# Strassen down projection with weight sums by accumulating transfers, in one fp32 encoder layer

## The edit

The down projection becomes one Strassen level (7 products in place of 8) over four inner parts of the 5632, of 3, 3, 3 and 2 chunk units. A part has 7 products, each on two column pairs, and each chunk is used by 12 matmuls. This makes 154 chunks in place of 88. The activation operands of the products (differences of quarters, then the split) are built on VectorE and ScalarE into a ring of four. Every block of results is added from the accumulators to the rows of `x_back`, 56 adds in place of 16. The weight sums with b12 and b22, in the up and the down projection, are no longer made by VectorE from two loaded blocks: GpSimd issues a transfer that reads the block from memory and adds it to the block in `f_raw`. Such a transfer starts when the low part of the chunk that used the block before has been made. VectorE still makes the sum with b21. The tail after the last product is arranged anew. The diff, cut to its core:

```diff
 FR = 3
-AR = 5
+AR = 4
 FK = DFF // P
+PARTS = (3, 3, 3, 2)
...
+DOWN = [(q, p, e, c) for q, m in enumerate(PARTS) for p in range(7) for e in range(2) for c in range(m)]
+DOWN_AT = {step: k for k, step in enumerate(DOWN)}
+BLOCKS = [(q, p, e) for q in range(len(PARTS)) for p in range(7) for e in range(2)]
...
+def built_at(operand):
+    return -6 + 2 * operand if operand < 3 else block_first(2 * (operand - 3)) + 4
...
-
+            return ((0, 1, 2), (2, 1, 0))[n % 2]
+
+        BLOCK = ("b11", "b12", "b22", "b22", "b12", "b21", "b21")
+        ADDS = (1, 2, 4)
...
-            for name, x in (("b11", a_set), ("b12", b_set), ("b22", c_set), ("b21", b_set)):
+            sum_set, low_set, next_set = raw_sets(n)
+            for p, x in ((0, sum_set), (3, low_set), (5, next_set)):
                 for c in range(4):
                     slot_loads[x, c] = slot_loads.get((x, c), 0) + 1
-                    load_of[n, name, c] = (x, c, slot_loads[x, c])
-        P2_SET = raw_sets(NQ)[0]
...
+            for j, p in enumerate(ADDS):
+                for c in range(4):
+                    load_of[n, p, c] = (low_set if p == 4 else sum_set, c, len(ADDS) * n + j + 1)
+            for c in range(4):
+                load_of[n, 6, c] = (sum_set, c, 4 * n + c + 1)
...
+        def down_block(q, p, e, c):
+
+            k0 = 4 * sum(PARTS[:q]) + 2 * c + (0 if BLOCK[p] in ("b11", "b12") else 2 * PARTS[q])
+            d = PAIRS[e][0 if BLOCK[p] in ("b11", "b21") else 1]
+            return w_down[:, k0:k0 + 2, d * 512:(d + 1) * 512]
...
+                if n == NQ - 1:
+                    sp.wait_ge(f_chunk_done, 28 * n + 8)
+                    for x in range(AR):
+                        act_load(0, x)
+                for p, first in ((3, 16), (0, 20), (5, 24)):
+                    for c in range(4):
+                        if p == 0:
+                            sp.wait_ge(f_t_added, 4 * n + c + 1)
+                        else:
+                            sp.wait_ge(f_lo_ready, 28 * n + first + c + 1)
...
+                for freed, following, p in ((4, q, 5), (5, q + 1, 3), (6, q + 1, 0)):
+                    if following < len(PARTS):
+                        for e in range(2):
+                            for c in range(PARTS[following]):
+                                if freed == 5:
+                                    sp.wait_ge(f_t_added, load_of["down", q, 6, e, c][2])
+                                else:
+                                    sp.wait_ge(f_lo_ready, 28 * NQ + DOWN_AT[q, freed, e, c] + 1)
+                                down_load(following, p, e, c)
...
+            def add_block(n, p, c):
+
+                x, slot, count = load_of[n, p, c]
+                last = {1: 0, 2: 4, 4: 12}[p]
+                pool.wait_ge(f_lo_ready, 28 * n + last + c + 1)
+                if count > 1:
+                    pool.wait_ge(raw_added[c], 16 * (count - 1))
+                pool.dma_start(raw_pieces(x, slot), up_block(n, p, c), accum_op=ALU.add).then_inc(raw_added[c], 16)
+
...
+            for n in range(NQ):
+                for p in ADDS:
+                    if n or p != 1:
+                        for c in range(4):
+                            add_block(n, p, c)
...
+            def add_down_block(q, p, e, c):
+
+                x, slot, count = load_of["down", q, p, e, c]
+                last = DOWN_AT[q, {1: 0, 2: 1, 4: 3}[p], e, c]
+                pool.wait_ge(f_lo_ready, 28 * NQ + last + 1)
+                chain = raw_added[3 * e + c]
+                if count > 1:
+                    pool.wait_ge(chain, 16 * (count - 1))
+                pool.dma_start(raw_pieces(x, slot), down_block(q, p, e, c), accum_op=ALU.add).then_inc(chain, 16)
...
+            def down_chunk(k, tiles, signal):
...
-                        if t < TT - 1:
-                            last.then_inc(S("tile_done"), 1)
+                o = (DOWN_SIDES if p in (1, 3, 5) else DOWN_SUMS)[e]
+                hi, lo = [x[(7 * q + p) % AR] for x in (pa_hi, pa_lo)]
+                for j in range(2):
+                    f = slice(j * 512, (j + 1) * 512)
+                    w = (f_hi[i % FR][:, f], f_lo[i % FR][:, f])
+                    first, stop = c == j == 0, c == PARTS[q] - 1 and j == 1
+                    for t in tiles:
+                        if p in (0, 1, 5):
+                            last = nat(o[:, t], t, hi, lo, 2 * c + j, w, first, stop)
+                        else:
+                            last = add_product(o[:, t], t, hi, lo, 2 * c + j, w, stop)
+                if signal:
+                    last.then_inc(*signal)
+
...
             def f_sum(i):
 
+                if i >= 28 * NQ + len(DOWN):
+                    return
                 if i >= 28 * NQ:
+                    q, p, e, c = DOWN[i - 28 * NQ]
+                    key = ("down", q, 5, e, c)
+                else:
+                    n, r, p, c = step(i)
+                    key = (n, 5, c)
+                if p != 6:
                     return
-                n, r, p, c = step(i)
-                if p not in (1, 2, 4, 6):
-                    return
-                a_set, b_set, c_set = raw_sets(n)
-                o, other = {1: (a_set, b_set), 2: (a_set, c_set), 4: (b_set, c_set), 6: (a_set, b_set)}[p]
-                for name in {1: ("b11", "b12"), 2: ("b22",), 4: (), 6: ("b21",)}[p]:
-                    x, slot, count = load_of[n, name, c]
-                    dve.wait_ge(raw_in[x][slot], 16 * count)
-                if i < 8:
-                    dve.wait_ge(f_lo_ready, i - 3)
-                if p in (2, 6):
-                    dve.wait_ge(f_t_added, sums_to(i - (4 if p == 2 else 16)))
-                o = f_raw[o][c][:, :]
-                dve.tensor_tensor(o, o, f_raw[other][c][:, :], ALU.add).then_inc(f_t_added, 1)
+                x, slot, count = load_of[key]
+                dve.wait_ge(raw_in[x][slot], 16 * count)
+                o = split_source(i)[:, :]
+                dve.tensor_tensor(o, o, f_raw[x][slot][:, :], ALU.add).then_inc(f_t_added, 1)
...
+            def act_sum(operand):
...
+                    return
...
+                o, one, other = {1: (pq_raw, p21_raw, p22_raw), 2: (pq_raw, p11_raw, pq_raw),
+                                 3: (pa_sum[operand % AR], p12_raw, pq_raw), 4: (pa_sum[operand % AR], p11_raw, p21_raw)}[p]
+                dve.tensor_tensor(o[:, k], one[:, k], other[:, k], ALU.subtract).then_inc(S("pa_summed"), 1)
...
+            def act_low(operand):
+
+                q, p = divmod(operand, 7)
+                k = slice(0, 2 * PARTS[q])
+                hi, lo = pa_hi[operand % AR][:, k], pa_lo[operand % AR][:, k]
+                src = (p11_raw, pq_raw, pq_raw, pa_sum[operand % AR], pa_sum[operand % AR], p12_raw, p22_raw)[p][:, k]
+                dve.wait_ge(S("pa_hi_ready"), operand + 1)
+                if p == 2:
+                    subtract_hi(lo, src, -1.0, hi, "pa_ready")
                 else:
-                    k = max(k for k in range(len(DOWN)) if DOWN[k][1] == d)
...
+            DOWN_SUMS = (pair[3], pair[2])
+            DOWN_SIDES = (pair[1], pair[0])
+
+            def add_down(b, tiles=range(2)):
+
+                q, p, e = BLOCKS[b]
+                h, half, sign = ((0, 0, ALU.add), (1, 1, ALU.add), (0, 1, ALU.subtract), (0, 1, ALU.add),
+                                 (1, 1, ALU.subtract), (0, 0, ALU.add), (1, 0, ALU.add))[p]
+                if len(tiles) == 1 and tiles[0] == 0:
...
+                d = PAIRS[e][half]
+                t0, t1 = tiles[0], tiles[-1] + 1
+                o = x_back[:, 2 * h + t0:2 * h + t1, d * 512:(d + 1) * 512]
+                source = (DOWN_SIDES if p in (1, 3, 5) else DOWN_SUMS)[e][:, t0:t1]
+                dve.tensor_tensor(o, o, source, sign).then_inc(S("row_added"), 1)
...
                 if i == 7:
                     row_means(1)
...
+                for operand in range(OPERANDS):
+                    if i == 28 * NQ + built_at(operand):
+                        act_sum(operand)
+                for b in range(NB2):
+                    if i == 28 * NQ + block_last(b) + (7 if b < 4 else 4):
+                        add_down(b)
```

More of the change, by code:

```diff
@@ L58, with block_first, block_last @@
 FR = 3
-AR = 5
+AR = 4
 FK = DFF // P
+PARTS = (3, 3, 3, 2)
 WO_ORDER = [(0, 0), (1, 0), (0, 1), (1, 1), (2, 0), (2, 1), (3, 0), (3, 1)]
[L66 to L83, removed]
+PAIRS = ((0, 1), (3, 2))
+DOWN = [(q, p, e, c) for q, m in enumerate(PARTS) for p in range(7) for e in range(2) for c in range(m)]
+DOWN_AT = {step: k for k, step in enumerate(DOWN)}
+BLOCKS = [(q, p, e) for q in range(len(PARTS)) for p in range(7) for e in range(2)]
+def block_first(b):
+    q, p, e = BLOCKS[b]
+    return DOWN_AT[q, p, e, 0]
+def block_last(b):
+    q, p, e = BLOCKS[b]
+    return DOWN_AT[q, p, e, PARTS[q] - 1]
+def built_at(operand):
+    return -6 + 2 * operand if operand < 3 else block_first(2 * (operand - 3)) + 4
+OPERANDS = 7 * len(PARTS)
```

(267 more changed lines are left out.)

190 lines of the change are left out of this document (74 added, 116 removed).

## The program it belongs to

```python
D_MODEL, SEQ, D_FF = 2048, 512, 5632
def reference(x, ...):
    ...
    hf = rmsnorm(x, norm_ffn[l])
    x = x + (jax.nn.silu(hf @ w_gate[l]) * (hf @ w_up[l])) @ w_down[l]
    return rmsnorm(x, norm_final)
```

## Where the time went without the edit

| | |
|---|---|
| Measured time, median of 3 | 2906.07 us |
| Profiled execution, its time and its span | 2905.38 us, 2903.3 us |
| TensorE busy (matmuls) | 2850.5 us, 98% |
| VectorE, ScalarE, GpSimd busy | 1378.9, 1115.4, 619.4 us |
| Matmuls of the down projection, from 2060 us on | 3 lines of 704 each, mean 389 ns of one |
| Memory read, written | 311.25 MB, 20.97 MB |

### One profiled run, no edit

How to read it: one execution, slowest core, us unless ns; L and a number is a source line. 1 busy time by engine, 2 the same in 40 slices (tenths; PEclk the granted TensorE clock), 3 DMA queues, 4 the chain that set the end, 5 groups by cost and what they waited for, 6 DMA issues and landing times.

```text
span 2903.3 us, 34636 instructions
## 1 busy us (share of the span) xinstructions
PE 2850.5 (98%) x13557; PEld 2369.5 (82%) x13557; DVE 1378.9 (47%) x1626; ACT 1115.4 (38%) x1473; POOL 619.4 (21%) x257
## 2 busy tenths in 40 slices
PE   8999999899999999999999999999999999999998
PEld 7888888788888888778877888888888888888886
DVE  3464665600034300110438878877777774333333
ACT  6433433321235422222346544444444443223223
POOL 6433433244433354444331000000000000000000
PEclk9999999899999999999999999999999999999999
DMA  7322222133332233343232333333333245443442
GB/s 234 117 80 73 79 74 77 55 89 106 87 88 73 81 100 95 102 159 95 87 109 102 131 131 131 131 124 131 123 131 113 103 154 196 153 147 136 152 148 106
DMA packets 330542, 334.03 MB, mean 115 GB/s; under 512 B 26712, under 2 KB 234928, under 8 KB 327344
## 3 DMA queue, kind: packets, MB, share of 16 engines
q1 hardware_dynamic: 329808, 331.95, 34.8%
q10 hardware_dynamic: 608, 0.32, 0.0%
HBM read 311.25 MB, written 20.97 MB: 114 GB/s over the span
## 4 chain that ended last, share of the span: by engine, by line
PE 78%; DVE 2%; issue 1%; ACT 0%; DMA 0%; SPq 0%; ACTq 0%; DVEq 0%
PE psum L577 19%; PE psum L578 19%; PE psum L579 19%; PE psum L862 5%; PE psum L863 5%; PE psum L864 5%; PE psum L1094 1%; PE psum L806 1%; PE psum L908 0%; PE psum L787 0%; DVE f_lo L2101 0%; DVE op_lo L1647 0%; PE psum L959 0%; DMA f_raw<-in_w_up 0%; PE psum L796 0%
## 5 line engine op out<-in xcount | busy, mean ns | idle before, releaser
L554 POOL TENSOR_TENSOR w_lo<-w_raw,w_hi 128x1024 fp32r<-128x1024 f32 x248 | 609.1, 2467 | 907.1 <-ACT w_hi L1171 905.8
L1514 ACT ACTIVATE f_hi<-f_raw 128x1024 fp32r<-128x1024 f32 x396 | 420.3, 1062 | 760.2 <-PE psum L579 498.3
L2101 DVE TENSOR_TENSOR f_lo<-f_raw,f_hi 128x1024 fp32r<-128x1024 f32 x392 | 480.0, 1225 | 463.4 <-ACT f_hi L1514 461.5
L577 PE MATMUL psum<-op_hi,w_lo 128*128 128x512 f32 x1216 | 486.8, 400 | 0.0
L579 PE MATMUL psum<-op_hi,w_hi 128*128 128x512 f32 x1216 | 474.7, 390 | 0.0
L578 PE MATMUL psum<-op_lo,w_hi 128*128 128x512 f32 x1216 | 474.3, 390 | 0.0
L1171 ACT ACTIVATE w_hi<-w_raw 128x1024 fp32r<-128x1024 f32 x248 | 258.1, 1056 | 236.4 <-PE psum L579 219.6
L577 PE MATMUL psum<-f_hi,pa_lo 128*128 128x512 f32 x704 | 274.1, 389 | 0.0
L579 PE MATMUL psum<-f_hi,pa_hi 128*128 128x512 f32 x704 | 273.9, 389 | 0.0
L578 PE MATMUL psum<-f_lo,pa_hi 128*128 128x512 f32 x704 | 273.9, 389 | 0.0
L579 PEld LDWEIGHTS psum<-op_hi,w_hi 128*128 128x128 f32 x1216 | 228.7, 188 | 49.1
(11 more groups left out here) (306 smaller groups left out, 4431.7 us busy)
## 6 DMA issues: line engine op xcount, KB each, us to landing
w_raw<-in_w_in SPq DMA_DIRECT2D x144, 512.0 KB, 3.8
f_raw<-in_w_gate SPq DMA_DIRECT2D x88, 512.0 KB, 4.7
f_raw<-in_w_up SPq DMA_DIRECT2D x88, 512.0 KB, 4.9
f_raw<-in_w_down SPq DMA_DIRECT2D x88, 512.0 KB, 4.7
pa_raw<-act_scratch SPq DMA_DIRECT2D x44, 512.0 KB, 3.9
w_raw<-in_w_out SPq DMA_DIRECT2D x32, 512.0 KB, 3.7
act_scratch<-c SPq DMA_DIRECT2D x22, 512.0 KB, 3.0
w_raw<-in_w_proj_a SPq DMA_DIRECT2D x16, 512.0 KB, 3.8
```

The costliest lines, as they stand in the source:

```text
L554: pool.tensor_tensor(w_lo[:, slot], w_raw[:, slot], w_hi[:, slot].bitcast(F32), ALU.subtract).then_inc(w_lo_ready, 1)
L577: pe.matmul(b[:, 0:n], wl, xh, start=start, stop=False)
L1514: act.activation(f_hi[i % FR][:, :], split_source(i)[:, :], ACT.Copy).then_inc(f_hi_ready, 1)
L2101: dve.tensor_tensor(f_lo[i % FR][:, :], split_source(i)[:, :], f_hi[i % FR][:, :].bitcast(F32), ALU.subtract).then_inc(f_lo_ready, 1)
```

## Timing with the edit

Change in run time: -1.2%.

The kernel with the change takes 2870.41 us, median of four runs from 2866.44 to 2871.28, against 2905.81 us for the kernel before beside it (four runs). The ratio is 0.9879, with a 95% interval from 0.9866 to 0.9891. The profiled execution took 2871.18 us and its span is 2869.4 us. So the change gained 35 us, where 54 us were forecast; 2870 us lies inside the range of 2838 to 2885 us.

A forecast was written before the change was run, and what follows sets the result against it. The prediction took TensorE to bound both feed-forward stages. From 2906 us it took 60 us for fewer matmuls and added 6 us for VectorE's delays, giving 2852 us, range 2838 to 2885 us.

The forecast's parts named there:

- 264 at 0.227 us or 60 us: Down projection: 1848 matmuls in place of 2112, each 0.227 us on TensorE, the difference of 60 us all on the path.
- The up projection gains nothing: Up projection: its matmuls stay and TensorE bounds it, so freeing VectorE (busy 632 of 800 us) of sums gains nothing.
- Even at twice that they fit: Accumulating transfers: wanted after 8.5 us, TensorE stands from about 11 us; twice a plain load's 4.7 to 4.9 us fits.
- the strongest way to the other side: Up projection: accumulating transfers take 13.5 us or more, TensorE stands 2 us at 33 products, 66 us; time 2918 us; slower 0.12.
- The tail I take as equal: Tail after the last product: claimed to take as long as before, so nothing in the sum.
- One to two us lost per part, and as much where the stages meet: 6 us: Down projection: VectorE falls behind where operand step, add and sum meet, costing one to two us per part; 6 us in all.

## Afterwards

### Why the prediction was right in direction and 18 us too low

**The main cause: 264 matmuls less.** The down projection has 1848 matmuls in place of 2112, and TensorE is the bound there. When the 264 were put back, with all else of the change in place, the time rose by 57 us, from 2870.4 to 2927.5 us. The prediction's term, 264 at 0.227 us or 60 us, was right to 5%. With the matmul count of before, the changed kernel was 22 us slower than the kernel before: the rest of the change, taken together, costs time.

**The up projection gains nothing: right in sum.** It takes 870.3 us where it took 869.9 us. Behind that stand small effects that cancel. From its first matmul to the last start in its line of `f_hi,a_lo`, shortly before its last product, it took 858.3 us before, 854.9 after, and 850.0 with the transfers of GpSimd plain, so that nobody made these sums. The difference is made at the start; from 1700 to 2300 us TensorE is never idle in any of the three. Up to 1600 us TensorE waited 6.9 us for VectorE before, 4.0 us after and 2.1 us with plain transfers, and its granted clock from 1540 to 1580 us was 0.91 before and 1.00 in the other two. So with plain transfers 8.3 us were gained there, and the adding transfers take 4.9 us of it back. That the gain is VectorE's freed time is read from these waits and was not tried alone. From there to the first matmul of the down projection it took 11.6 us before and 15.4 us after, and so the 3.4 us of gain that were left are lost again.

**"Even at twice that they fit": the step that failed.** The prediction argued from the steady up projection that an adding transfer may take 8.5 us before anything waits and about 11 us before TensorE stands, against 4.7 to 4.9 us for a plain one, and from there on left the transfers out of the sum. In the steady stage that holds: 6.2 us, and no wait of TensorE in 600 us. But where the down projection begins, 4 MB of residual are loaded in one burst, the DMA engines are full (a share of 1.04 to 1.12 in each 5 us from 2415 to 2465 us), and the adding transfers land in 18.8 us (median), not twice but four times the plain load. That is past both limits, and past the 6 x 2.7 - 2.3 = 14 us that the same sum gives here, where a product of three chunk units has six chunks and not four (an estimate); TensorE stands. Without the burst the down projection was 10.5 us shorter; with the burst and plain transfers it was 11.1 us shorter. It takes the two together: an adding transfer uses the DMA engines 49.5 / 26.9, or 1.8 times, as much as a plain one of the same bytes. The kernel before loads the same 4 MB some 20 us into the down projection, but only plain loads beside it, and TensorE was busy there in 80 of 80 us. The prediction knew that the DMA share would roughly double, and it did (0.34 to 0.78 in the up projection), but it took this mean for every stretch. It did name slow transfers, of 13.5 us or more, as the strongest way to the other side, but looked for them at the 33 products of the up projection that use one, where they landed in 6.2 us. That 2870 us still lay in its range was the width of the range, not foresight of this loss.

The Trainium skill, "Collectives: The Full Stack", section "The bandwidth ceiling: the fold count and why AG ≠ RS ≠ AR", says of the reduce step of a collective that it reads two sources and so needs two read descriptors per chunk where a copy needs one, which about halves its rate. The 1.8 times here agrees with it, for a single core and a destination in on-chip memory; nearly the same bytes also took 26112 packets when added and 13755 when plain, though what a packet holds is not shown.

**"The tail I take as equal": wrong by 8 us.** From the start of the last matmul to the end it took 12.6 us before and 20.4 us after. VectorE, not TensorE, ends the new tail. After its last split it goes through gains, two full-row scalings of 2.35 us and adds in program order, and reaches the last tile's add 11.5 us after TensorE starts its last matmul. With the two scalings cut to 16 columns the tail was 16.2 us. The other 3.6 us have about the size of an add (1.2 us), a wait for two squares on ScalarE (1.5 us) and two gains (1.3 us) that stand between the two rows; this is read from the trace and was not tried.

**One to two us lost per part, and as much where the stages meet: 6 us, about right in size.** Of the 436.3 us of the down projection 1848 x 0.227 = 419.5 us are matmuls. The burst with the adding transfers is 10.5 us, and some 6 us remain. The mechanism was right too, as far as the trace shows it. TensorE's own waits outside the burst are the same in the kernel after, without the burst and with plain transfers: 2.0 us before the down projection's first matmul (part of what the last stretch of the up projection lost), then 1.2, 1.2 and 0.9 us, in the kernel after at 2527, 2643 and 2778 us. After 2484 us ScalarE waits for no transfer of weights there. The first two of these waits in the kernel after, and VectorE ahead of the second (start, us, instruction):

```profile
2408.28 0.74 PE L948 MATMUL psum<-f_hi,a_lo 128*128 128x512 f32 x1 [1.97 <-DVE f_lo L2221]
2527.49 0.50 PE L948 MATMUL psum<-f_hi,pa_lo 128*128 128x512 f32 x1 [1.16 <-DVE f_lo L2221]
...
2523.43 1.75 DVE L2351 TENSOR_TENSOR pa_lo<-pq_raw,pa_hi 128x1536 fp32r<-128x1536 f32 x1
2525.09 1.21 DVE L2374 TENSOR_TENSOR x_back<-x_back,psum 128x1024 f32<-128x1024 f32 x1
2526.22 1.22 DVE L2221 TENSOR_TENSOR f_lo<-f_raw,f_hi 128x1024 fp32r<-128x1024 f32 x1
```

The split that TensorE waits for stands behind an operand step and an add of results in VectorE's program, as the prediction had it. At 2643 us it is the same; at 2408 us it stands behind an add and two operand steps, which keep VectorE from 2402.4 to 2407.0 us. For the 0.9 us the trace names no cause. The three waits in the down projection account for 3.2 of the 6 us; the rest was not told apart.

Together: -60 for the matmuls, +10.5 for the burst, +6 for the smaller waits, +7.8 for the tail and +2 for an up projection that began 2 us later make -34, where the spans differ by 33.9 us. The 2 us are no cost of the change: with the residual left out, with plain transfers and with the rows scaled short it began at 1540.3 to 1540.6 us, as before. Two terms that the forecast put at nothing, the burst and the tail, are 18 us.

### What to carry to other kernels

When adds are moved from an engine that nobody waits for into transfers, price them in the stage's busiest 20 us and not by its mean: ask what else is loaded at the seams between stages, and whether a transfer of twice the cost still lands inside the lead that the buffers give. A tail is a stage of its own: follow the engine that writes the last rows through its program order, since the matmuls may end well before it. To find what a matmul is worth, put the removed ones back with the rest of the change in place.

### What the runs showed of the hardware

- An accumulating transfer of 512 KB took 1.8 times the DMA engine time of a plain one from the same queue (49.5% for 50.34 MB against 26.9% for 50.06 MB in 600 us) and landed in 6.2 us against 4.0 us.
- Its issue also holds GpSimd longer: 115.57 us for 96 of them, 1.20 us each, against 68.74 us for 95 plain ones, 0.72 us each.
- It loses more than a plain one beside other traffic. With the same burst of residual loads the median landing was 18.8 us for the adding and 8.6 us for the plain transfers.
